# Head norms of the first layer by heads between the retention's masks, modulation rows spread over the attention

### What does this kernel compute?

```python
a = diff_attention(dq, dk, dv, lam)                     # 4 heads of 128
a = rmsnorm(a, diff_norm_g) * (1.0 - lambda_init)
a = a.reshape(B, S, 512)
r_fwd = retention_direction(rq, rk, rv, log_gamma[0], False)
r_bwd = retention_direction(rq[:, ::-1], rk[:, ::-1], rv[:, ::-1], log_gamma[1], True)[:, ::-1]
r = group_norm(r_fwd + r_bwd, ret_norm_g)               # 4 heads of 128: mean and variance per head
r = silu(rg) * r.reshape(B, S, 512)
x = x + concatenate([a, r], axis=-1) @ w_out
...
ada = silu(c) @ w_ada + b_ada                           # second layer: six vectors of 1024
```

### Which lines change?

The rows of the modulation are placed anew: seven instead of four between the attention's units, three between the retention's heads as before, two instead of five after them. The product of the gate `rg` and the gain `retg` is taken inside the attention loop. The squares, scaling and gain of the attention half, and the moments of the retention by heads, are placed after single masks; the retention's normalising and gating is by heads. ScalarE takes a root after each head's copy. The turning of `xn` is by halves, each with its own semaphore: first the four blocks of the attention half, then those of the retention half.

```diff
@@ -62,9 +62,9 @@
 
 
 
-ADA_DIFF = {1: (0, 1), 7: (2,), 13: (3,)}
-ADA_RET = {1: (4,), 2: (5,), 3: (6,)}
-ADA_LAST = (7, 8, 9, 10, 11)
+ADA_DIFF = {1: (0, 1), 3: (2,), 5: (3,), 7: (4,), 10: (5,), 13: (6,)}
+ADA_RET = {1: (7,), 2: (8,), 3: (9,)}
+ADA_LAST = (10, 11)
 QUAD = 32
 
 N_IN1, N_OUT1, N_WQ, N_Z, N_ADA, N_CONV, N_QK, N_V, N_O, N_BR, N_OUT2 = 6, 2, 4, CK // 4, 12, 6, 2, 2, 2, 8, 2
@@ -289,6 +289,7 @@
         sv16 = part(stat, 52, 16).rearrange("p (b h) -> p b h", b=TB)
         st32 = part(stat, 36, 32).rearrange("p (b h) -> p b h", b=TB)
         dinv = part(stat, 68, 4)
+        hmean = part(stat, 76, 4)
         den = part(stat, 72, 4)
         epsc, epsc2 = part(stat, 164, 1), part(stat, 165, 1)
 
@@ -316,7 +317,7 @@
         dec_arg, dec_done = sem("dec_arg"), sem("dec_done")
         sc_done, sc_max, sc_exp, a_ready = sem("sc_done"), sem("sc_max"), sem("sc_exp"), sem("a_ready")
         o_done, o_free, hn_arg, hn_done = sem("o_done"), sem("o_free"), sem("hn_arg"), sem("hn_done")
-        rs_done, rp_ready, mix_ready = sem("rs_done"), sem("rp_ready"), sem("mix_ready")
+        rs_done, rp_ready, mix_ready, mix_a = sem("rs_done"), sem("rp_ready"), sem("mix_ready"), sem("mix_a")
 
         key_done, key_free = sem("key_done"), sem("key_free")
         g_arg, g_exp, eid_ready, idx_ready = sem("g_arg"), sem("g_exp"), sem("eid_ready"), sem("idx_ready")
@@ -657,7 +658,12 @@
                     ret_values(h - 1)
                 modulation(ADA_RET.get(h, ()))
             modulation(ADA_LAST)
-            norm_transposes(TR_MIX, xn, mix_ready, 1, 0)
+
+            pe.wait_ge(o_free, len(units) + H)
+            for half, ready in enumerate((mix_a, mix_ready)):
+                pe.wait_ge(ready, 1)
+                for tb in range(TB):
+                    transposes(TR_MIX + half * TB + tb, [xn[:, tb, (4 * half + c) * P:(4 * half + c + 1) * P] for c in range(4)])
             pe.wait_ge(tr_free, TR_MIX + 8)
             all_read(S_OUT1)
             pe.wait_ge(in_bias, 16)
@@ -1046,20 +1052,24 @@
                     a_turned(n - 2)
                 if n >= 3:
                     o_taken(n - 3)
+            def head_root(n):
+
+                act.wait_ge(hn_arg, n + 1)
+                t = sv16[:, :, n - 1] if n else st16
+                root(t, t, P, hn_done)
+
             for h in range(H):
                 n = H * TB + h
                 act.wait_ge(o_done, n + 1)
                 act.activation(xn[:, :, 512 + h * P:512 + (h + 1) * P],
                                (tps if h % 2 else obk)[:, 0, :].rearrange("p (b n) -> p b n", b=TB), ACT.Copy).then_inc(o_free, 1)
+                head_root(h)
             act.dma_start(ada_bias, d["b_ada_2"]).then_inc(in_bias, 16)
-            act.wait_ge(hn_arg, 1)
-            root(st16, st16, P, hn_done)
-            act.wait_ge(hn_arg, 2)
-            root(sv16, sv16, P, hn_done)
+            head_root(H)
             act.dma_start(subk, d["keys1"]).then_inc(in_keys, 16)
             act.wait_ge(mm_done, 4 * S_OUT1)
             act.activation(ada_parts, obk[:, 1, :].rearrange("p (k n) -> p k n", k=2), ACT.Copy).then_inc(mm_free, 4 * N_ADA)
-            norm_turned(TR_MIX, hT)
+            turned(TR_MIX, 2 * TB, lambda j: hT[:, 4 * (j // TB):4 * (j // TB) + 4, (j % TB) * P:(j % TB + 1) * P])
             act.wait_ge(ada_done, 1)
             act.activation(ada_rows, obk[0:N_ADA, 0, :].rearrange("p (k n) -> p k n", k=2), ACT.Copy).then_inc(ada_held, 1)
             act.wait_ge(ada_held, 1)
@@ -1273,7 +1283,7 @@
                 s = n % TB
                 act.wait_ge(w_arg, n + 1)
                 act.activation(wts[:, n % 2, s * P:T], wts[:, n % 2, s * P:T], ACT.Exp).then_inc(w_exp, 1)
-            act.wait_ge(hn_arg, 3)
+            act.wait_ge(hn_arg, H + 2)
             root(st32, st32, P, hn_done)
             for n in range(N_O * TB):
                 act.wait_ge(mm_done, 4 * S_O2 + n + 1)
@@ -1415,7 +1425,43 @@
                     maxima(n)
                 if n:
                     mixed(n - 1)
-
+                if n == 2:
+
+                    v.wait_ge(mm_free, 4 * S_ADA + 4)
+                    v.tensor_tensor(rg, rg, bcast(retg, 1, [P, TB, 512]), ALU.mult)
+
+            full = [P, TB, H, P]
+            a = xn[:, :, 0:512].rearrange("p b (h n) -> p b h n", h=H)
+
+            def of_head(t, h):
+                return t[:, :, h * P:(h + 1) * P]
+
+            def attention_squares():
+                v.wait_ge(o_free, H * TB)
+                link(v.tensor_tensor(sq16, a, a, ALU.mult))
+                v.tensor_reduce(st16, sq16, AX, ALU.add).then_inc(hn_arg, 1)
+
+            def attention_scaled():
+                v.wait_ge(hn_done, 1)
+                link(v.reciprocal(st16, st16))
+                link(v.tensor_scalar(st16, st16, 1.0 - LAMBDA_INIT, None, ALU.mult))
+                link(v.tensor_tensor(a, a, bcast(st16, 3, full), ALU.mult))
+
+            def head_moments(h):
+                r = of_head(xn[:, :, 512:1024], h)
+                v.wait_ge(o_free, H * TB + h + 1)
+                link(v.tensor_reduce(hmean, r, AX, ALU.add))
+                link(v.tensor_scalar(hmean, hmean, 1.0 / P, None, ALU.mult))
+                link(v.tensor_tensor(r, r, bcast(hmean, 2, [P, TB, P]), ALU.subtract))
+                link(v.tensor_tensor(sq16[:, :, h, :], r, r, ALU.mult))
+                v.tensor_reduce(sv16[:, :, h], sq16[:, :, h, :], AX, ALU.add).then_inc(hn_arg, 1)
+
+            def head_gated(h):
+                r = of_head(xn[:, :, 512:1024], h)
+                v.wait_ge(hn_done, h + 2)
+                link(v.reciprocal(sv16[:, :, h], sv16[:, :, h]))
+                link(v.tensor_tensor(r, r, bcast(sv16[:, :, h], 2, [P, TB, P]), ALU.mult))
+                return v.tensor_tensor(r, r, of_head(rg, h), ALU.mult)
 
             for h in range(H):
                 v.wait_ge(dec_done, h + 1)
@@ -1426,30 +1472,19 @@
                     at = (TB - 1 - j) * P
                     v.scalar_tensor_tensor(rP[:, h % 2, j, :], proj[:, j, :], QK ** -0.5, decay[:, h, at:at + T],
                                            ALU.mult, ALU.mult).then_inc(rp_ready, 1)
-
-
-            full = [P, TB, H, P]
-            a = xn[:, :, 0:512].rearrange("p b (h n) -> p b h n", h=H)
-            r = xn[:, :, 512:1024].rearrange("p b (h n) -> p b h n", h=H)
-            v.wait_ge(o_free, H * TB)
-            link(v.tensor_tensor(sq16, a, a, ALU.mult))
-            v.tensor_reduce(st16, sq16, AX, ALU.add).then_inc(hn_arg, 1)
-            v.wait_ge(hn_done, 1)
-            link(v.reciprocal(st16, st16))
-            link(v.tensor_scalar(st16, st16, 1.0 - LAMBDA_INIT, None, ALU.mult))
-            link(v.tensor_tensor(a, a, bcast(st16, 3, full), ALU.mult))
-            link(v.tensor_tensor(a, a, diffg.unsqueeze(1).unsqueeze(1).to_broadcast(full), ALU.mult))
-            v.wait_ge(o_free, H * TB + H)
-            link(v.tensor_reduce(st16, r, AX, ALU.add))
-            link(v.tensor_scalar(st16, st16, 1.0 / P, None, ALU.mult))
-            link(v.tensor_tensor(r, r, bcast(st16, 3, full), ALU.subtract))
-            link(v.tensor_tensor(sq16, r, r, ALU.mult))
-            v.tensor_reduce(sv16, sq16, AX, ALU.add).then_inc(hn_arg, 1)
-            v.wait_ge(hn_done, 2)
-            link(v.reciprocal(sv16, sv16))
-            link(v.tensor_tensor(r, r, bcast(sv16, 3, full), ALU.mult))
-            link(v.tensor_tensor(xn[:, :, 512:1024], xn[:, :, 512:1024], bcast(retg, 1, [P, TB, 512]), ALU.mult))
-            v.tensor_tensor(xn[:, :, 512:1024], xn[:, :, 512:1024], rg, ALU.mult).then_inc(mix_ready, 1)
+                if h == 1:
+                    attention_squares()
+                if h == 2:
+                    attention_scaled()
+                    head_moments(0)
+
+
+            v.tensor_tensor(a, a, diffg.unsqueeze(1).unsqueeze(1).to_broadcast(full), ALU.mult).then_inc(mix_a, 1)
+            for h in range(1, H):
+                head_moments(h)
+            for h in range(H):
+                i = head_gated(h)
+            i.then_inc(mix_ready, 1)
 
 
             for s in range(N_OUT1):
@@ -1828,7 +1863,7 @@
             x32 = xn[:, :, :].rearrange("p b (h n) -> p b h n", h=MH)
             link(v.tensor_tensor(x32, hm, hm, ALU.mult))
             v.tensor_reduce(st32, x32, AX, ALU.add).then_inc(hn_arg, 1)
-            v.wait_ge(hn_done, 3)
+            v.wait_ge(hn_done, H + 2)
             link(v.reciprocal(st32, st32))
             link(v.tensor_tensor(hm, hm, bcast(st32, 3, [P, TB, MH, P]), ALU.mult))
             v.wait_ge(in_mhg, 16)
```

### Where does the old version spend its time?

The page is one execution under the profiler, slowest core; times in us unless marked ns, Lnnn a source line. Parts: engine busy times, 40 slices in busy tenths (PEclk is TensorE's granted clock), DMA queues, the critical chain, the costliest instruction groups (busy, mean ns, idle before and its releaser), DMA issues.

```text
span 3508.7 us, 48468 instructions
## 1 busy us (share of the span) xinstructions
PE 3281.1 (94%) x16136; PEld 1949.3 (56%) x16136; DVE 2234.1 (64%) x4824; ACT 1212.5 (35%) x3233; POOL 831.8 (24%) x686
## 2 busy tenths in 40 slices
PE   8988998889999999978999999999888999999997
PEld 4444557545666666644445444445754666666664
DVE  1063498987888776772133400159898778877677
ACT  1141104886545550011011100110588554555001
POOL 0000043423333333330000000014342333333342
PEclk9998999999999999999998999999999999999998
DMA  3135226999999999981211122222799999999997
GB/s 151 72 120 204 84 85 255 357 362 359 420 418 416 402 403 414 420 370 68 84 60 54 47 72 73 72 96 76 284 357 352 369 409 410 413 397 404 416 421 324
DMA packets 129958, 927.36 MB, mean 264 GB/s; under 512 B 14848, under 2 KB 15744, under 8 KB 18208
## 3 DMA queue, kind: packets, MB, share of 16 engines
q0 software_dynamic: 73728, 536.90, 37.8%
q1 hardware_dynamic: 52416, 377.51, 27.2%
q10 hardware_dynamic: 3680, 11.36, 0.9%
HBM read 923.59 MB, written 2.12 MB: 264 GB/s over the span
## 4 chain that ended last, share of the span: by engine, by line
PE 57%; DMA 14%; DVE 13%; issue 11%; ACT 3%; DVEq 1%; POOL 1%; POOLq 0%; ACTq 0%
PE proj L536 19%; DMA ring<-in_experts,idx 14%; PE proj L528 11%; PE proj L784 9%; PE obk L775 7%; DVE xn L1585 4%; DVE ring L1568 4%; PE proj L709 4%; PE tps L738 2%; ACT hot L1108 1%; PE tps L492 1%; PE obk L869 1%; DVE hT L1624 1%; DVE hT L1604 1%; ACT hot L1112 1%
## 5 line engine op out<-in xcount | busy, mean ns | idle before, releaser
L784 PE MATMUL proj<-wring,hT 128*128 128x512 f32 x2048 | 952.1, 608 | 50.7 <-DVE hT L1624 50.6
L444 POOL DMA_INDIRECT ring<-in_experts,idx x512 | 683.9, 1336 | 1280.7 <-DVE xn L1585 1172.5
L1568 DVE SCALAR_TENSOR_TENSOR ring<-ring,xn 128x1024 f32<-128x1024 f32 x512 | 608.4, 1220 | 171.2 <-DMA ring<-in_experts,idx 170.5
L775 PE MATMUL obk<-hT,wring 128*128 128x256 f32 x3072 | 694.2, 379 | 0.0
L775 PEld LDWEIGHTS obk<-hT,wring 128*128 128x128 f32 x3072 | 583.6, 190 | 159.4 <-issue 86.6
L1585 DVE SCALAR_TENSOR_TENSOR xn<-ring,coef,xn 128x1024 f32<-128x1024 f32 x512 | 628.6, 1280 | 22.5
L784 PEld LDWEIGHTS proj<-wring,hT 128*128 128x128 f32 x2048 | 378.0, 192 | 439.0 <-issue 376.9
L1108 ACT ACTIVATE hot<-iotab,away 128x128 bf16<-128x128 bf16 x1856 | 567.3, 391 | 0.1
L536 PE MATMUL proj<-hT,wring 128*128 128x512 f32 x1280 | 561.9, 597 | 3.3 <-ACT hT L963 2.3
L536 PEld LDWEIGHTS proj<-hT,wring 128*128 128x128 f32 x1280 | 243.7, 192 | 302.2 <-issue 299.7
L465 POOL TENSOR_TENSOR ring<-ring 128x2048 bf16<-128x2048 bf16 x14 | 56.9, 4061 | 1336.0 <-DVE ring L1528 1336.0
(11 more groups left out here) (263 smaller groups left out, 2088.9 us busy)
## 6 DMA issues: line engine op xcount, KB each, us to landing
wring<-in_slabs SPq DMA_DIRECT2D x356, 1024.0 KB, 8.8
ring<-in_experts,idx POOLq DMA_INDIRECT x512, 10.6
x_res<-in_x SPq DMA_DIRECT2D x4, 512.0 KB, 7.7
ring<-in_keys ACTq DMA_DIRECT2D x2, 1024.0 KB, 8.8
out<-x_res SPq DMA_DIRECT2D x4, 512.0 KB, 2.6
ring<-ada_rows ACTq DMA_DIRECT2D x1, 1536.0 KB, 7.8
ring<-in_norm_pre ACTq DMA_DIRECT2D x2, 512.0 KB, 10.4
ring<-ada_rows ACTq DMA_DIRECT2D x1, 1024.0 KB, 20.8
```

What stands on the lines that cost most here:

```text
L444: pool.indirect_dma_start(rows[:, r, :], None, d[f"experts{layer + 1}"], bass.IndirectOffsetOnAxis(idx[:, k, r:r + 1], 0)).then_inc(row[r] ...
L775: m = pe.matmul(obk[:, j % 2, 0:DT], wring[:, k, at + c * P:at + (c + 1) * P], hT[:, c, GB * P:T], start=(c == 0), stop=(c == DC - 1))
L784: m = pe.matmul(proj[:, 2 * b + c, :], coef_t[:, j % 2, b * P:(b + 1) * P], wring[:, k, at + c * 512:at + (c + 1) * 512], start=False, sto ...
L1568: v.scalar_tensor_tensor(rows[:, r, 0:D], rows[:, r, 0:D], 1.0, xn[:, r % GB, :], ALU.mult, ALU.mult, accum_out=dots[:, r:r + 1]).then_inc ...
```

### How long did it take before?

| what | value |
|---|---|
| median of 3 runs | 3521.99 us |
| profiled execution's own time / its span | 3510.49 us / 3508.7 us |
| busy TensorE / VectorE / ScalarE / GpSimd | 94% / 64% / 35% / 24% |
| mean granted TensorE clock | 0.976 of full speed |
| slab load `wring<-in_slabs`, 1024 KB | 8.8 us from issue to landing (median) |
| 200 to 250 us (attention) | TensorE busy 42.4, VectorE 43.7, ScalarE 32.1 us; clock 0.94; 130 GB/s |
| 266 to 289 us (retention, later part) | TensorE busy 23.0, VectorE 10.0 us; clock 1.00; 235 GB/s |
| 289 to 313 us (head norms) | TensorE busy 13.9, VectorE 21.4 us; clock 0.68; 402 GB/s |
| 313 to 323 us (turning and fold) | TensorE busy 9.1, VectorE 0.0 us; clock 0.74; 284 GB/s |

### What did the forecast say?

The prediction took attention, retention and tail as successive, the tail bound nearly all by VectorE's norms before the projection. Attention +6.0 and tail -18.5 made -12.5 us; with some lower-clock slack, 3510 us, range 3504 to 3517.

### What happened to the run time?

Change in run time: -0.56%.

The changed kernel takes 3505.34 us, the median of 8 runs (3495.22 to 3511.98), against 3526.56 us (3521.79 to 3529.86) of the kernel before, 8 runs in the same series, three of which gave the 3521.99 us known beforehand. The ratio, taken over all runs of the series, is 0.9944, with a 95% interval of 0.9932 to 0.9956: 19.7 us less (15.5 to 24.0); the two medians alone differ by 21.2. The profiled execution took 3507.11 us, span 3505.3 us.

What follows compares the result with a forecast made beforehand.

Steps and rivals of the forecast that it cites:

- The tail loses 18.5 us: From last value products to output projection: 34.1 us, nearly all VectorE, gives way to 15.6 us after the last product.
- The attention pays 6.0 us: Attention loop: more single modulation rows add 5.5 us, gain times gate 2.3, with 1.8 given back by a hidden row.
- The rows would not wait in the attention: Attention loop: rows cost only their 1.85 us each; slab waits at units 3, 5 and 7 belonged to the slower case.
- The stronger of the ways to a slower end: Attention units 3, 5, 7: rows each wait some 4 us for slabs; part of a combined case of about 3525 us.
- Turning of the second half only, 3.8 us: Tail, after the gating: only the second half remains to be turned, about 3.8 us, half of the turnings before.
- Slack for the lower clock: Some unsized time lost to a lower TensorE clock, which was 0.68 in the tail before.
- The total, 3510 us: Whole kernel: 6.0 - 18.5 = -12.5 us plus some clock slack gives 3510 us; faster by over 0.3% had chance 0.60.

### Why the prediction held, and what it left out

The main cause is that two waits in the tail, lying over each other, were both shortened: VectorE's head norms and TensorE's modulation rows (products with the second layer's weights) that wait for their weight slabs. The tail is the time from the start of the retention's last value products to the output projection; in it the normalised heads are also turned (transposed by TensorE) and the rows' parts summed in a fold. It fell from 37.85 to 19.75 us, for 5.9 us more in the attention: 12.2 us less in the stage. The series gave 19.7 us less (15.5 to 24.0). In the points below, what stands in bold is a step of the prediction, or the question that it left.

- **The tail loses 18.5 us.** It lost 18.1. After the last product came the copy, one head's moments, four gatings, the turning of one half and the fold: 15.9 us, 15.6 predicted. VectorE's idle time around the masks (the products of scores and decay) fell from 17.5 to 7.2 us, and the masks kept their place. The tail before was not VectorE's work alone, as the prediction nearly has it: VectorE also stood idle 6.4 us for ScalarE's root of the attention half, which ScalarE's program order put behind the copy of the last head. With a root after each head's copy the same reciprocal waits 0.0 us (L1438 before, L1446 after). Splitting by heads costs 0.5 us for each full operation: four of 0.69 us take the place of one of 2.29. By the Trainium skill (VectorE: DVE Perf Modes, "The TRN2 errata"), a float32 addition of two tensors takes 151 cycles besides its elements, 691 ns at 512 and 2291 ns at 2048; the products and differences of two tensors in these traces agree, with 692 ns and 2279 to 2293 ns.
- **Whose gain it is.** Here the prediction left out a step. It booked the spreading of the rows over the attention as a cost alone and the whole 18.5 us to the norms. With the norms by heads and the rows left late, the tail was 34.5 us: TensorE's weight loads waited 19.2 us for slabs and the norms were ready 13.0 us before its rows, and the kernel took 3521.4 us against 3527.6. With the rows spread and the norms left whole, the tail stayed at 38.05 us and the kernel took 3532.7 us. The sum used the freed TensorE without saying what freed it.
- **The attention pays 6.0 us.** It paid 5.9. The parts were priced a little low: three single rows alone cost 6.0 us (5.5 predicted), the product of gate and gain alone 2.3; together 5.9, so 2.4 us are hidden (1.8 predicted), the row at the attention's unit 3 beneath the product.
- **The rows would not wait in the attention.** The stronger of the ways to a slower end, waits of 4 us for the slabs at units 3, 5 and 7, did not come: the attention's length is that of the added work.
- **Turning of the second half only, 3.8 us.** It took 4.0. With both halves held until the gating ended, the turning took 7.1 us and the tail was 3.1 us longer.
- **Slack for the lower clock.** In the changed kernel's first trace none was needed, as the windows below show; in its second trace the fold's products took 1.88 us a pair instead of 1.03, and the tail 21.4 us. The Trainium skill (TensorE: Matmul & The Clock Gate, Part 1) says that the switch falls differently from run to run of one kernel; the two traces agree, with 1.7 us between them in this stage.
- **The total, 3510 us.** The measured 3505.34 us lies in the range of 3504 to 3517, in part by luck. The sum was taken off 3521.99 us, a median of three runs; all eight of the series give 3526.56, and off that the same 12.5 us make 3514, 9 us above the measured time. The stage's 12.2 us are not the measured 19.7, whose interval ends at 15.5; run again, the same kernel was 17.6 us faster (12.3 to 22.6). So the step from the stage to the whole, that nothing else changes, is the one that missed, by about 7 us in the first series.
- **Where the further 7 us come from.** With five full-width operations put before the gating the kernel was within the noise of the kernel before (2.1 us below it, 5.3 below to 1.4 above), though its projection started 4.4 us later. With both halves turned late the projection started 8.3 us earlier and the time fell 13.0 (8.5 to 17.6); with the norms by heads and late rows, 1.4 us earlier and 5.6 (1.8 to 9.5). All these kernels with norms by heads are 4 to 8 us below what their projection's start says; the one with the rows spread alone is not clearly so (5.9 us later, 4.2 us slower, 1.1 to 7.8). Two traces of the kernel before differ by 8.7 us behind the projection, so single traces cannot place it; the first is the short one, with 150.6 us in a stretch of the first expert layer that takes 155.9 to 159.5 us in seven other traces. Against the second trace of the kernel before, 3517.8 us, the changed kernel's 3505.3 us is 12.5 us less, which is no more than the stage gives, so the traces show nothing of the further 7 us and only the timed runs do. It stays open whether this is an effect of the changed program behind the stage or a run of chance.

The granted clock where the tail lies, 285 to 322 us in the kernel before and 291 to 311 us in the changed one (columns: stretch, length, busy us of PE, PEld, DVE, ACT, POOL, clock, DMA share, GB/s):

```profile
285.00:322.00 37.00, 26.04 (x147) 10.75 (x146) 21.46 (x13) 7.87 (x13) 0.00 (x0) 0.72 0.93 370
```

```profile
291.00:311.00 20.00, 15.31 (x108) 8.97 (x100) 12.46 (x24) 6.44 (x13) 0.00 (x0) 0.91 0.92 368
```

### What carries over to other kernels?

Where an engine waits for a join, list all that has to arrive, not only what came last: here the norms came last, the rows ended 1.8 us before them (311.2 against 313.0 us), and shortening either alone was worth at most 3.4 us of tail, both together 18. Work that only has to be done somewhere belongs where its engine's wait is covered by another engine's work: a row beneath the extra VectorE operation was free, the rows with nothing over them cost about 2 us each (6.0 us for three). To size a gain of half a per cent, take the stage from the trace and the whole from a timed series, and say when the two do not meet.

### What did the runs show of the hardware?

Two executions of the same program, with the projection's start equal within 0.4 us, ended 9.1 us apart (3508.7 and 3517.8 us). The same fold of four products took 1.9 us in one trace of the changed kernel and 3.6 us in another, at granted clocks of 1.00 and 0.50, the upper level of 2.4 GHz and the lower of 1.2. Idling TensorE cost more here than the idle time: 11.65 us of VectorE work before the gating lengthened the tail by 13.9 us, with 0.50 granted to the second half's turning and the fold that followed.
